# Gathers between the steps of the slot sums, dots spread over the stages of a pick, and another home for one weight block

### What is the reference?

```python
def chunk(xb):                                   # 128 rows
    q = (xb @ w_q).reshape(PEER_CHUNK, PEER_HEADS, D_KEY)
    s1 = jnp.einsum('thc,hkc->thk', q[..., :D_HALF], keys1)
    s2 = jnp.einsum('thc,hkc->thk', q[..., D_HALF:], keys2)
    v1, i1 = lax.top_k(s1, PEER_TOPK)            # 8 heads, 128 keys, top 16
    v2, i2 = lax.top_k(s2, PEER_TOPK)
    cand = (v1[..., :, None] + v2[..., None, :]).reshape(..., 256)
    cand_idx = (i1[..., :, None] * N_KEYS + i2[..., None, :]).reshape(..., 256)
    sc, j = lax.top_k(cand, PEER_TOPK)
    idx = jnp.take_along_axis(cand_idx, j, axis=-1)   # 128 experts a row, of 16384
    g = jax.nn.softmax(sc, axis=-1)
    act = jax.nn.gelu(jnp.einsum('thkd,td->thk', u[idx], xb))
    return jnp.einsum('thk,thkd->td', g * act, v[idx])
```

### What does the change do?

GpSimd issues eight of the gathers between the steps of each of three slot sums (two of tile 1, one of tile 2) instead of after them, and no longer waits for the last query before the first gather. VectorE takes the 14 dots of a pick in ten stages, one or two at each, where it took four at each of the first three and two at the fourth. The second half of tile 0's gather indices is made at stage 7 of the pick instead of stage 2. 24 lone dots come before the scatter instead of 16, so that 4 are left behind it instead of 12. In layer 0 the fourth block of the query weights lies in the place of the mixer's output weights instead of in the ring of gathered rows, and its load waits for the mixer's last product instead of for the stores of the states.

```diff
@@ -59,13 +59,14 @@
 TDS = [sum(RP[layer][1:]) for layer in range(DEPTH)]
 GROUPS = [t // GRP for t in TDS]
 GROUPS_TO = [0, GROUPS[0]]
-DOTS_A_PICK = 14
+DOTS_AT = [2, 1, 2, 1, 1, 2, 1, 1, 2, 1]
+DOTS_A_PICK = sum(DOTS_AT)
 
 EXP_AFTER = [12, 40, 78]
 SL_AFTER = [56, 82]
 SCATTER_FROM = 84
 HOTS = 4
-LONE_DOTS = 16
+LONE_DOTS = 24
 NORM_LOAD = 160
 BETWEEN = NK - SCATTER_FROM
 SCATTER_AT = [[SCATTER_FROM + s * BETWEEN // GROUPS[layer] for s in range(GROUPS[layer])] for layer in range(DEPTH)]
@@ -279,7 +280,7 @@
     ACTS = place("act", [128, NK, TD], cell=[RA0])
     EXP = [place(f"expert_rows{n}", [128, D], cell=[RING0 + 4 * n * D]) for n in range(RING)]
     ROWS = place("gathered_rows", [N0, GRING, D], cell=[GRING0])
-    WQ_AT = [[RA0 + 32 * D, RA0 + 48 * D, RING0, GRING0], [RA0 + 16 * D * j for j in range(4)]]
+    WQ_AT = [[RA0 + 32 * D, RA0 + 48 * D, RING0, RA0 + 8 * D], [RA0 + 16 * D * j for j in range(4)]]
     WQS = [[place(f"peer_w_q{layer}_{j}", [128, C, 512], cell=[WQ_AT[layer][j]]) for j in range(4)] for layer in range(DEPTH)]
     QTS = [place(f"peer_q{layer}", [128, 4, 4 * TT], cell=[RA0 + (0, 64 * D)[layer]]) for layer in range(DEPTH)]
     KT = place("keys_t", [128, 2, PH, NK], cell=[RING0 + 4 * 4 * D])
@@ -531,7 +532,7 @@
         store(o["state_h_sample"][0], STN[1:1 + DB, :])
         store(o["state_conv_prompt"][0, 0], STN[1 + DB:DB + CW, :])
         store(o["state_conv_sample"][0].rearrange("b j d -> (b j) d"), STN[DB + CW:NST, :])
-        sp.wait_ge(stored, STORES[0])
+        computed(sp, ("out", 0, NT - 1, 1))
         load_wq(0, (3,))
         wf = a["fox_w_in"][0].rearrange("(c p) n -> p c n", p=128)
         sp.dma_start(WFF[:, :, :], wf[:, :, 3 * D:3 * D + H]).then_inc(wff_loaded, 16)
@@ -616,7 +617,7 @@
             g.indirect_dma_start(out=LPN[:, n, :], out_offset=None, in_=cl_dram,
                                  in_offset=bass.IndirectOffsetOnAxis(ap=PIDX[:, n:n + 1], axis=0)).then_inc(logf_loaded, 16)
 
-        def find_slots(layer, i, hh):
+        def find_slots(layer, i, hh, between):
 
             r = RP[layer][i]
             n = (layer * NT + i) * 2 + hh
@@ -625,9 +626,11 @@
                 eq = EQ[0:r, half, :, :]
                 eq4 = eq.rearrange("p (h k) a -> p h k a", h=4)
                 steps.add(g.tensor_tensor(eq4, eq4, I16F[0:r, n % 2, half:8:2, :].unsqueeze(2).to_broadcast([r, 4, TK, TK]), ALU.mult))
+                between()
                 steps.wait()
                 for w in (8, 4, 2):
                     steps.add(g.tensor_tensor(eq[:, :, 0:w], eq[:, :, 0:w], eq[:, :, w:2 * w], ALU.add))
+                    between()
                     steps.wait()
                 ins = g.tensor_tensor(SLN[0:r, i, half, hh * 64:hh * 64 + 64].unsqueeze(2), eq[:, :, 0:1], eq[:, :, 1:2], ALU.add)
                 if half == 0:
@@ -648,20 +651,23 @@
             g.tensor_tensor(hot, hot, SLT[:, 2, n * GRP:(n + 1) * GRP].unsqueeze(2).to_broadcast([128, GRP, NK]), ALU.mult).then_inc(hot_a_ready, 1)
 
         def experts(layer):
-            find_slots(layer, 0, 0)
+            find_slots(layer, 0, 0, lambda: None)
             g.wait_ge(idx_ready, 2 * layer + 1)
-            computed(g, ("q12", layer, 7))
             for n in range(GRING):
                 gather(layer, n)
-            find_slots(layer, 0, 1)
-            done = GRING
+            find_slots(layer, 0, 1, lambda: None)
+            sent = [GRING]
+
+            def next_gather():
+                gather(layer, sent[0])
+                sent[0] += 1
+
             for p in range(4):
-                for n in range(done, (p + 1) * DOTS_A_PICK + GRING):
-                    if n == SLOTS // 2:
-                        g.wait_ge(idx_ready, 2 * layer + 2)
-                    gather(layer, n)
-                done = (p + 1) * DOTS_A_PICK + GRING
-                find_slots(layer, 1 + p // 2, p % 2)
+                while sent[0] < (p + 1) * DOTS_A_PICK + GRING:
+                    next_gather()
+                find_slots(layer, 1 + p // 2, p % 2, next_gather if p < 3 else lambda: None)
+            done = sent[0]
+            g.wait_ge(idx_ready, 2 * layer + 2)
             for n in range(done, done + LONE_DOTS):
                 gather(layer, n)
             done += LONE_DOTS
@@ -1501,19 +1507,18 @@
             pick(layer, 0, 1, index_at(2, 0))
             sent = [0]
             for p in range(4):
-                late = index_at(2, 1)
-                left = [DOTS_A_PICK]
+                late = index_at(7, 1)
+                stage = [0]
 
                 def between():
                     if p == 0:
                         late()
-                    for _ in range(min(4, left[0])):
+                    for _ in range(DOTS_AT[stage[0]]):
                         dot(layer, sent[0])
                         sent[0] += 1
-                        left[0] -= 1
+                    stage[0] += 1
 
                 pick(layer, 1 + p // 2, p % 2, between)
-                assert left[0] == 0
                 if p % 2 == 0:
                     weigh(layer, p // 2)
             weigh(layer, NT - 1)
```

### What did one profiled run look like?

One profiled execution on the slowest core, in us unless ns is written; L12 is line 12 of the kernel. 1 busy time (PEld: TensorE's weight loads), 2 busy tenths in 40 slices (PEclk: granted clock), 3 DMA queues, 4 the chain that ended last, 5 costly groups with the idle time before them and its releaser, 6 DMA issues. The chain is left out here.

```text
span 2392.6 us, 31216 instructions
## 1 busy us (share of the span) xinstructions
PE 2213.8 (93%) x12223; PEld 1997.4 (83%) x12223; DVE 1363.1 (57%) x2879; ACT 427.2 (18%) x1201; POOL 900.8 (38%) x810
## 2 busy tenths in 40 slices
PE   7899998969999999989989999999866998999994
PEld 5559998969999999984557775999865998999994
DVE  1537577759985555541032223547776998554447
ACT  1401211136630000000011110121102663000000
POOL 2001544467763343300121000145445877333332
PEclk9899999989999999999967678999988999999997
DMA  6230887778889999962432015058868787999995
GB/s 203 99 133 29 321 320 298 272 260 268 270 287 409 409 408 408 409 241 85 146 135 83 18 71 193 1 220 336 339 241 301 260 286 266 409 409 409 409 409 213
DMA packets 180386, 615.06 MB, mean 257 GB/s; under 512 B 19860, under 2 KB 21908, under 8 KB 179984
## 3 DMA queue, kind: packets, MB, share of 16 engines
q1 hardware_dynamic: 101392, 327.75, 36.4%
q0 software_dynamic: 78848, 285.31, 32.1%
HBM read 608.77 MB, written 4.22 MB: 256 GB/s over the span
## 5 line engine op out<-in xcount | busy, mean ns | idle before, releaser
L844 PE MATMUL bank<-x_transposed,expert_rows 128*128 128x208 f32 (+1 forms) x4096 | 714.0, 334 | 0.0
L873 PE MATMUL bank<-act,expert_rows 128*128 128x208 f32 (+1 forms) x4096 | 697.8, 334 | 11.6 <-DVE act L1535 11.6
L873 PEld LDWEIGHTS bank<-act,expert_rows 128*128 128x128 f32 x4096 | 696.7, 191 | 12.5 <-DVE act L1535 11.9
L844 PEld LDWEIGHTS bank<-x_transposed,expert_rows 128*128 128x128 f32 x4096 | 695.5, 191 | 0.4 <-issue 0.2
L1487 DVE SCALAR_TENSOR_TENSOR x_nat<-gathered_rows,gather_w,x_nat 128x1024 f32<-128x1024 f32 x256 | 328.9, 1285 | 294.6 <-DMA gathered_rows<-peer_v,gather_idx 293.7
L1479 DVE CUSTOM_DVE_ANT_0 gathered_rows<-gathered_rows,x_nat 128x1024 f32<-128x1024 f32 x256 | 328.8, 1295 | 202.3 <-DMA gathered_rows<-peer_u,gather_idx 201.9
L642 POOL DMA_INDIRECT gathered_rows<-peer_v,gather_idx x256 | 242.9, 949 | 389.3 <-DVE x_nat L1487 364.9
L642 POOL DMA_INDIRECT gathered_rows<-peer_u,gather_idx x256 | 266.6, 1042 | 233.2 <-DVE u_dot_x L1479 134.5
L627 POOL TENSOR_TENSOR hit<-hit,top_idx_f 128x1024 f32<-128x1024 f32 (+2 forms) x24 | 58.4, 2432 | 485.5 <-DVE hit L1452 485.4
L648 POOL TENSOR_TENSOR hot_a<-hot_a,slots_t 128x512 f32<-128x512 f32 x100 | 176.6, 1767 | 57.6 <-DVE hot_a L1525 57.5
L815 PE MATMUL bank<-x_transposed,peer_w_q 128*128 128x128 f32 (+2 forms) x1024 | 148.0, 305 | 3.7 <-ACT x_transposed L1014 3.7
(11 more groups left out here) (242 smaller groups left out, 1783.1 us busy)
## 6 DMA issues: line engine op xcount, KB each, us to landing
expert_rows<-peer_u_t SPq DMA_DIRECT2D x256, 512.0 KB, 5.2
expert_rows<-peer_v SPq DMA_DIRECT2D x256, 512.0 KB, 8.0
peer_w_q<-peer_w_q SPq DMA_DIRECT2D x8, 2048.0 KB, 17.3
fox_w_in<-fox_w_in SPq DMA_DIRECT2D x6, 2048.0 KB, 8.5
rg_w_in<-rg_w_in SPq DMA_DIRECT2D x4, 2048.0 KB, 17.6
rg_w_out<-rg_w_out SPq DMA_DIRECT2D x1, 4096.0 KB, 12.8
gathered_rows<-peer_u,gather_idx POOLq DMA_INDIRECT x256, 6.9
gathered_rows<-peer_v,gather_idx POOLq DMA_INDIRECT x256, 11.2
```

What stands on the lines that cost most here:

```text
L844: last = pe.matmul(ps(name, 128, 0, TDS[layer]), lhsT=EXP[slot][:, c * 128:c * 128 + 128], rhs=XT[:, c, N0:N0 + TDS[layer]], start=c == 0, ...
L873: last = pe.matmul(ps(name, 128, 0, TDS[layer]), lhsT=EXP[slot][:, c * 128:c * 128 + 128], rhs=ACTS[:, b, 0:TDS[layer]], start=b == 0, sto ...
```

### What were the times without the change?

| | |
|---|---|
| median of 3 runs | 2393.4 us (2392.13 to 2394.02) |
| the profiled execution's own time | 2394.62 us |
| its span | 2392.6 us |
| TensorE (PE) busy | 2213.8 us (93%) |
| VectorE (DVE) busy | 1363.1 us (57%) |
| GpSimd (POOL) busy | 900.8 us (38%) |
| ScalarE (ACT) busy | 427.2 us (18%) |
| DMA | 615.06 MB, mean 257 GB/s |
| VectorE waiting for gathered rows of `u` | 201.9 us, 91 waits |
| VectorE waiting for gathered rows of `v` | 293.7 us, 247 waits |
| TensorE waiting for the `hot_a` of the scatter | 41.1 us, 3 waits |
| TensorE waiting for `y_t` at the end of layer 1 | 19.0 us, once |
| TensorE's u part begins (layer 0) | 248.11 us |
| TensorE's v part begins (layer 0, layer 1) | 698.87 us, 2019.46 us |

### What was expected?

The prediction took TensorE to set the pace through 128 expert blocks, stopped by two waits a layer; gains of 7 us in layer 0 and 16 + 10 us in layer 1 sum to 33 us, giving 2361 us, range 2346 to 2377.

### What happened to the run time?

Run time went down by 1.3%.

The changed kernel takes 2360.76 us (median of 4 runs, 2358.42 to 2363.69), the kernel before 2393.57 us beside it; the ratio is 0.9865, 95% interval 0.9847 to 0.9882. The profiled execution has a span of 2356.7 us against 2392.6 us.

The account below looks back on a forecast made before the run.

Parts of the forecast that it names:

- The main cause: TensorE at tile 1's slots: the third pick ends before block 56 in both layers, removing waits of 15.6 and 25.7 us.
- The picks go from 56 to about 45 us: VectorE's picks: gathers inside the slot sums, started before the queries end, bring periods near 56 us to near 45.
- Block 78 gates the last normalisation: Tile 2's exponentials, which VectorE's last normalisation needs, run only after block 78, near 471 and 1785 us; VectorE idles before it.
- The extra lone dots cost 14 us a layer: Between last normalisation and scatter: 24 dots instead of 16 add some 8 x 1.7 = 14 us.
- The scatter opens 7 and 16 us earlier: Scatter in layers 0 and 1: opens near 518 and 1836 us instead of 525 and 1852.5; its stage keeps its length.
- Layer 1's end gives 10 us more: Row additions at layer 1's end, at DMA share 1.00: eight rows fewer in that stretch take off another 10 us.
- The weight block lands in time: Query weight load: lands well before its use, as the DMA engines are idle from 150 to 170 us.
- The terms 7 + 16 + 10 = 33: Whole kernel: 7 us from layer 0's scatter, 16 from layer 1's, 10 from layer 1's end, so 33 us faster.
- The slower case: GpSimd's sums, tied to the dots, leave picks as long; eight extra dots delay both scatters 14 us: about 2411 us; slower 0.04.

### Why was the prediction right?

**The main cause.** The kernel became 32.8 us faster, to 2360.8 us, because VectorE now normalises tile 1's weights before TensorE ends block 56. TensorE had waited 15.6 us (layer 0) and 25.7 us (layer 1) there, and both waits are gone; the eight more lone dots before each scatter take part of that back. It takes only that the third pick be in time. With the dots spread alone, the gathers behind the slot sums and the weight block in its old place, the kernel took 2358.1 us; with only the block's new place and the earlier first gather (and the same 24 lone dots) it took 2375.3 us, with no wait left in layer 0 and 10.2 us in layer 1. The kernel before with 24 lone dots took 2408.4 us. So either of these two parts removes most of the wait, and together they give no more than the spread dots alone.

**The picks go from 56 to about 45 us.** The last three of a layer took 41.5 to 47.2 us where they had taken 54.6 to 58.6, the first of layer 1 took 47.0 where it had taken 73.6, and VectorE's wait for rows of `u` fell from 201.9 to 46.5 us over the kernel. Right in the number, but for the wrong part of the change: the prediction gave it to the gathers inside the slot sums and the earlier start, and did not name the spread dots. The earlier start alone left the picks at 55 to 58 us. With the dots spread, putting all gathers back behind the sums made the picks up to 5 us longer and cost nothing in time (2358.1 against 2357.8 us). Gathers inside the sums without spread dots were not run. The likely reason is that five rows wait in the ring, and dots at one or two a stage draw on them slowly enough to last most of a sum; a pick then had one long wait of 4 to 5 us, where the kernel before had 6 to 9 us at that place and several of 1 to 1.6 us behind it. The 45 us themselves were read loosely: VectorE's 126.7 busy us in three picks are 42 us each.

**Block 78 gates the last normalisation, so VectorE idles and part of the gain is lost.** Forecast at 471 and 1785 us, measured at 470.1 and 1783.0, after 59.0 and 42.8 us of idleness. With the weight block back in its old place and the first gather behind the last query, all dots came some 15 us later. The normalisation stayed where it was (224.8 and 208.0 us after the start of the u part, with and without the delay), and so did the kernel's time (2357.8 us); the delay came out of the idle time. Taking the 24 dots before that normalisation instead of behind it gave 2307.4 us, 53 us less, and took TensorE's waits before the scatter from 65 to 16 us.

**The extra lone dots cost 14 us a layer.** Going back from 24 to 16 opened the scatters 13.9 and 12.1 us earlier and made the changed kernel 17.3 us faster (2343.4 us); adding eight to the kernel before made it 14.5 us slower. This part of the change is a loss, which the prediction's terms said without drawing the line: the rest is worth 50 us.

**The scatter opens 7 and 16 us earlier, by the forecast; it was 4.7 and 18.8.** The absolute forecast for layer 0, 518 us, met 517.6, but 2.8 of the 7.5 us had been won before the experts began, and not by the change; its own part is 4.7 us. In layer 1 it is 18.8 us, somewhat more than 16: from the normalisation to the scatter 24 dots took 47.1 us, not 51.5. The scatter stage kept its length, as forecast (174.1 and 166.4 us against 173.8 and 167.0).

**Layer 1's end gives 10 us more, by the forecast; it gave 13.1.** From the v part to the end of the additions it took 333 to 336 us in the six runs with 4 dots left (334.8 with the change) and 346.4 and 347.8 us in the two with 12, at 396 to 398 GB/s and a DMA share of 1.00 to 1.01 in the three that were looked at. With 4 left, TensorE's v part and VectorE's additions end within a microsecond of each other (2331.9 and 2331.3 us), so moving more rows should bring no more there; no run tried it.

**The weight block lands in time.** In the changed kernel no product of the queries waited for a weight load, as in the kernel before.

**That the sum hit to the microsecond is luck.** The terms 7 + 16 + 10 = 33 stand against 4.7 + 18.8 + 13.1 = 36.6 in the profiled runs: one term too large, two too small. The other stages of these two runs add up to 0.7 us the other way, so their spans differ by 35.9 us; the medians differ by 32.8 us, because the profiled run of the changed kernel is one of its two faster ones and that of the kernel before is above its median.

**The slower case did not come.** It said that GpSimd's sums, tied to the dots, would leave the picks as long as they were, and was priced at 2411 us; the kernel before with 24 lone dots, which has such picks, took 2408.4. The sums did become longer (one took 31 us with its eight gathers, where one alone took 14), but VectorE's picks did not.

### What carries over to other kernels?

Where one engine must deliver by a certain block of another, time won beyond that point is worth nothing until the next gate moves: read off the slack at each gate before pricing a faster stage, and look for work that can be put into the idle time that it opens. Spread the users of a small ring before making its producer cleverer. Price each part of a bundled change alone: here one part gave 50 us and another took 17 back.

### What did the runs show of the hardware?

- Gathers in quick succession mostly took GpSimd 0.93 to 0.94 us each with 0.30 us between, as long as it did nothing else (some took 1.4 to 1.9); in one slot sum, between its steps, they took 0.95 to 3.47 us, and the two halves of that sum, with eight gathers in them, 31 us (1651.80 to 1682.9) where a sum alone took 14.1 us in the kernel before (1583.63 to 1597.74). GpSimd's timeline, changed kernel, layer 1:

```profile
1660.47 0.73 POOL L632 TENSOR_TENSOR hit<-hit 128x256 f32<-128x256 f32 x1
1661.36 3.47 POOL L645 DMA_INDIRECT gathered_rows<-peer_u,gather_idx  x1 [0.16 <-issue]
1664.84 0.42 POOL L632 TENSOR_TENSOR hit<-hit 128x128 f32<-128x128 f32 x1
```

  The Trainium skill ("Perfetto Trace Analysis", DMA Instruction — SWDGE (GPSIMD)) says that such a span ends when the descriptors are made, not when the data has moved. The trace agrees: spans of 0.94 us stand beside a median of 6.2 us to landing for rows of `u`.
- The same three additions of a sum took 2.54 us while VectorE ran its top-16 search (and as long a moment later, at 1542.31 us, while VectorE stood idle), and 4.26 us when its dots had begun. GpSimd's timeline, changed kernel, layer 1:

```profile
1537.02 2.54 POOL L632 TENSOR_TENSOR hit<-hit 128x512 f32<-128x512 f32 x3
...
1564.09 4.26 POOL L632 TENSOR_TENSOR hit<-hit 128x512 f32<-128x512 f32 x3
```

  The Trainium skill ("SBUF — State Buffer", SBUF: two separate sides) says that a VectorE operation with two inputs in SBUF and a GpSimd operation that reads SBUF block each other for a whole instruction. A dot has two such inputs, a search one, and the trace agrees: the dot beside these additions was longer too, 2.04 us where most take 1.23. No run here separates it from other causes.
- A wait cost TensorE something behind it as well. The 416 matmuls behind block 56 of layer 0 took 75.93 us behind the wait of 15.6 us and 73.31 us without it. Windows of layer 1 from block 57 to block 78, the kernel before and the changed one (columns as above, the granted clock third from the end):

```profile
1752.00:1815.00 63.00, 62.26 (x369) 62.29 (x370) 39.97 (x134) 9.51 (x26) 32.80 (x30) 0.95 0.79 296
```

```profile
1723.00:1784.00 61.00, 61.00 (x378) 60.98 (x378) 15.20 (x46) 10.84 (x28) 20.24 (x21) 1.00 0.78 283
```

  Behind the wait of 25.7 us the granted clock is 0.95, a mean of its two levels (1.00 is 2.4 GHz, the other is 1.2 GHz); without the wait it is 1.00. With the weight block's new place and the earlier first gather alone, a first wait of 10.2 us put the last normalisation of layer 1 off by 12.2 us against the changed kernel, which has no such wait (220.2 against 208.0 us after the start of the u part).
